# A hybrid encoder layer on eight cores: down weights in three transfers, a new placement of the middle stage, a later last scaling, roots ahead of the first weight loads

## The diff under test

- Start: the loads of the gate/up weights move behind the first roots in GpSimd's order (weight 0 waits for input tile 1, weights 1 to 3 for input tile 4); the squares of tiles 1 and 3 go to VectorE; ScalarE does a one-element tanh first.
- Each block of down weights comes in three transfers of up to two chunks, 2.1 units apart in the order.
- A hosted middle stage is placed by a weight for each unit (0.15 for a carried down, 0.45 for a down, columns/512 for a gate or an up) in place of one place per unit.
- The final scaling of a tile moves from 1.1 to 3.1 units behind its last down, its store from 1.5 to 3.2.

```diff
-    for n in range(4):
-        yield ("load_gu", n)
     for t in range(6):
         if t < 5:
             yield ("sq", t, 0)
-            yield ("rstd", t, 0)
+        if t == 1:
+            yield ("load_gu", 0)
         if t > 0:
+            yield ("rstd", t - 1, 0)
             yield ("xn", t - 1, 0)
             yield ("flip", t - 1, 0)
+    for n in range(1, 4):
+        yield ("load_gu", n)
...
             if u[0] == "down" and u[3] == pass_tiles(u[1])[-1] and u[4] == 1:
-                places.append((x + 0.1, ("load_wd", u[1] * 4 + u[2] + 1)))
+                places += [(x + 0.1 + 2.1 * part, ("load_wd", u[1] * 4 + u[2] + 1, part)) for part in range(3)]
             if u[0] == "down" and u[2] == 3 and u[4] == 1 and PASSES[u[1]][0] == 1:
                 t = u[3]
-                places += [(x + 0.5, ("sq", t, 3)), (x + 1.0, ("rstd", t, 3)), (x + 1.1, ("final", t)),
-                           (x + 1.5, ("store", t))]
+                places += [(x + 0.5, ("sq", t, 3)), (x + 1.0, ("rstd", t, 3)), (x + 3.1, ("final", t)),
+                           (x + 3.2, ("store", t))]
...
             steps = mid_steps(p, 1 <= p <= 6)
             last = max(x for x, _ in steps)
-            first = 0.0 if 1 <= p <= 6 else 4.5
-            scale = (len(fills) - 2.0 - first) / last
-            places += [(first + x * scale, st) for x, st in steps]
+            room = [0.0]
+            for u in fills[:-2]:
+                if u[0] == "down":
+                    w = 0.15 if u[1] < s else 0.45
+                else:
+                    w = pass_groups(s)[u[3]][1] / 512
+                room.append(room[-1] + w)
+            first = room[0] if 1 <= p <= 6 else room[4] + 0.1
+            for x, st in steps:
+                w = first + (room[-1] - 0.001 - first) * x / last
+                k = max(i for i in range(len(room)) if room[i] <= w)
+                places.append((k + (w - room[k]) / (room[k + 1] - room[k]) - 0.001, st))
...
+        def square_on_dve(t, use):
+            return use == 0 and t in (1, 3)
...
+            e.wait_ge(power_set, 1)
+            e.activation(out=RD[:, 0, 0:1], in_=POWER[:], func=AF.Tanh).then_inc(table_in, 1)
...
+                elif kind == "sq" and square_on_dve(*s[1:]):
+                    _, t, use = s
+                    e.wait_ge(*rows_ready(t, use))
...
+                    e.scalar_tensor_tensor(out=HID[:, 0:2, 0:512], in0=rows(t, use).rearrange("p (a b) -> p a b", a=2),
+                                           scalar=1.0 / D, in1=rows(t, use).rearrange("p (a b) -> p a b", a=2),
+                                           op0=ALU.mult, op1=ALU.mult,
+                                           accum_out=SS[:, use, t:t + 1]).then_inc(summed_dve, 1)
...
                     if n < 4:
-                        e.wait_ge(h_first[n], 16)
+                        e.wait_ge(h_first[1 if n == 0 else 4], 16)
...
-                    n = s[1]
-                    chunks = BLOCKS[n % 4]
-                    if n > 0:
+                    _, n, part = s
+                    chunks = BLOCKS[n % 4][2 * part:2 * part + 2]
+                    if n > 0 and part == 0:
                         e.wait_ge(*full(*last_down(n - 1)))
...
-                    e.dma_start(out=WD[:, 0:len(chunks), :],
+                    e.dma_start(out=WD[:, 2 * part:2 * part + len(chunks), :],
```

More of the change, by code:

```diff
@@ L199, in order @@
         if s == 0:
-            places += [(8.2, ("load_wd", 0)), (60.2, ("load_const", 0)), (84.2, ("load_const", 3)), (96.2, ("load_const", 1))]
+            places += [(8.2, ("load_wd", 0, 0)), (12.2, ("load_wd", 0, 1)), (16.2, ("load_wd", 0, 2)), (60.2, ("load_const", 0)), (84.2, ("load_const", 3)), (96.2, ("load_const", 1))]
         if s == 1:
@@ L360, in build_program @@
         recast = sem("recast")
-        mask_in, gain_in = sem("mask_in"), sem("gain_in")
+        mask_in, gain_in, table_in = sem("mask_in"), sem("gain_in"), sem("table_in")
         id_in, small_in, tables_in, win_in, wout_in, pool_in = [
             sem(n) for n in ("id_in", "small_in", "tables_in", "win_in", "wout_in", "pool_in")]
+        summed_dve = sem("summed_dve")
         power_set, summed, eased, rooted, normed = [sem(n) for n in ("power_set", "summed", "eased", "rooted", "normed")]
@@ L404, in wd_ready @@
             k = len([m for m in range(n + 1) if wd_cast_load(*divmod(m, 4)) == cast])
-            return wd_cast if cast else wd_in, 16 * k
+            return wd_cast if cast else wd_in, 48 * k
         def wd_stored(n):
@@ L438, in rows, with summed_by @@
             return XS[:, xs_tiles.index(t) % 2, :] if use == 0 and t >= HS else H[:, t % HS, :]
+        def square_on_dve(t, use):
+            return use == 0 and t in (1, 3)
+        sq_of = {False: [s for s in STEPS if s[0] == "sq" and not square_on_dve(*s[1:])],
+                 True: [s for s in STEPS if s[0] == "sq" and square_on_dve(*s[1:])]}
+        def summed_by(t, use):
+            dve = square_on_dve(t, use)
+            return summed_dve if dve else summed, sq_of[dve].index(("sq", t, use)) + 1
         def flip_to(t, use):
@@ L605, in scalar_program @@
                                  scale=0.5).then_inc(tanh_done, 1)
-                elif kind == "sq":
+                elif kind == "sq" and not square_on_dve(*s[1:]):
                     _, t, use = s
                     e.wait_ge(*rows_ready(t, use))
-                    if nth(*s) > 1:
-                        e.wait_ge(summed, nth(*s) - 1)
+                    if summed_by(t, use)[1] > 1:
+                        e.wait_ge(summed, summed_by(t, use)[1] - 1)
                     e.activation(out=JUNK[:], in_=rows(t, use), func=AF.Square, scale=1.0 / 32.0,
@@ L700, in vector_program @@
                                            op1=ALU.add).then_inc(psum_free[bank(*s)], 1)
+                elif kind == "sq" and square_on_dve(*s[1:]):
+                    _, t, use = s
+                    e.wait_ge(*rows_ready(t, use))
+                    if summed_by(t, use)[1] > 1:
+                        e.wait_ge(summed_dve, summed_by(t, use)[1] - 1)
+                    e.scalar_tensor_tensor(out=HID[:, 0:2, 0:512], in0=rows(t, use).rearrange("p (a b) -> p a b", a=2),
+                                           scalar=1.0 / D, in1=rows(t, use).rearrange("p (a b) -> p a b", a=2),
+                                           op0=ALU.mult, op1=ALU.mult,
+                                           accum_out=SS[:, use, t:t + 1]).then_inc(summed_dve, 1)
                 elif kind == "flip":
@@ L749, in vector_program @@
                     e.wait_ge(exp_done, 2 * nth("score", t, 3))
+                    e.wait_ge(table_in, 1)
                     e.reciprocal(out=RD[:, t % 2, :], in_=DEN[:, t % 2, :]).then_inc(rden_done, 1)
@@ L820, in pool_program @@
                     _, t, use = s
-                    e.wait_ge(summed, nth("sq", t, use))
+                    e.wait_ge(*summed_by(t, use))
                     e.tensor_scalar(out=SS[:, use, t:t + 1], in0=SS[:, use, t:t + 1], scalar1=1e-6, scalar2=None,
@@ L868, in sync_program @@
                 elif kind == "load_wd" and s[1] < 4 * NPASS and not wd_cast_load(*divmod(s[1], 4)):
-                    n = s[1]
+                    _, n, part = s
                     ps, blk = divmod(n, 4)
[L871 to L877, removed]
+                    chunks = BLOCKS[blk][2 * part:2 * part + 2]
+                    rs = slice(chunks[0] * 128, (chunks[-1] + 1) * 128)
+                    if part == 0:
+                        e.wait_ge(*full(*last_down(n - 1)))
+                        if wd_keep(*divmod(n - 1, 4)):
+                            e.wait_ge(*wd_stored(n - 1))
+                        if PASSES[ps][0] == 0 and ps <= 5:
+                            e.wait_ge(*wd_stored((1 if blk < 2 else 3) * 4 + blk))
+                    e.dma_start(out=WD[:, 2 * part:2 * part + len(chunks), :],
                                 in_=wd_b[PASSES[ps][0]][rs, :].rearrange("(c p) n -> p c n", p=128)).then_inc(wd_in, 16)
```

## What the kernel has to compute

```python
def rms_norm(x, g):
    y = x * lax.rsqrt(jnp.mean(x * x, axis=-1, keepdims=True) + EPS)
    return y * g

def swiglu(x, w_gate, w_up, w_down):
    return (jax.nn.silu(x @ w_gate) * (x @ w_up)) @ w_down

# x: (8, 4096, 1024) float32, D_FF = 2816, DEPTH = 1
h = x
for l in range(DEPTH):
    h = h + 0.5 * swiglu(rms_norm(h, ffn1_norm[l]), ffn1_w_gate[l], ffn1_w_up[l], ffn1_w_down[l])
    u = rms_norm(h, mix_norm[l]) @ w_in[l]
    q, k, v, pc = jnp.split(u, [512, 640, 768], axis=-1)
    # partial rotary on q and k; 8 query heads, 2 key heads, head size 64
    a = window_attention(q, k, v, sink_logits[l])          # 128 tokens to either side, a sink per head
    p = multiscale_pool(pc, pool_w[l], pool_scale[l])      # centred means over 2, 4, 8, 16 tokens
    h = h + jnp.concatenate([a, p], axis=-1) @ w_out[l]
    h = h + 0.5 * swiglu(rms_norm(h, ffn2_norm[l]), ffn2_w_gate[l], ffn2_w_up[l], ffn2_w_down[l])
return rms_norm(h, final_norm)
```

## Baseline

| | |
|---|---|
| time, median of 3 runs | 2486.76 us (fastest 2485.53) |
| the profiled execution: its own time | 2494.01 us |
| its span on the slowest core | 2492.5 us (eight cores: 2460.1 to 2492.5) |
| TensorE busy | 2316.4 us, 93% |
| VectorE, ScalarE, GpSimd busy | 1379.2, 805.8, 237.7 us |
| chain that ended last | TensorE 73%, DMA 13%, issue 5%, VectorE 5%, ScalarE 3% |
| moved by DMA | 366.03 MB, mean 147 GB/s |

### One profiled run, no edit

One profiled execution on the slowest core, in us unless ns is written; L12 is line 12 of the kernel. 1 busy time (PEld: TensorE's weight loads), 2 busy tenths in 40 slices (PEclk: granted clock), 3 DMA queues, 4 the chain that ended last, 5 costly groups with the idle time before them and its releaser, 6 DMA issues.

```text
span 2492.5 us, 39253 instructions; the slowest of 8 cores (2460.1 to 2492.5 us)
## 1 busy us (share of the span) xinstructions
PE 2316.4 (93%) x12708; PEld 1124.7 (45%) x12708; DVE 1379.2 (55%) x2381; ACT 805.8 (32%) x1541; POOL 237.7 (10%) x485
## 2 busy tenths in 40 slices
PE   5997999899989999799999999999999989999996
PEld 3553444344434444344444444444444435544442
DVE  2444664466644556346664566645665456656544
ACT  2122441134412344123442144312442125434311
POOL 1111011111111100001000010000000010000100
PEclk9998999999999999899999999999999989999998
DMA  8899557877888798645235443344424453332442
GB/s 145 147 167 227 112 97 127 153 200 169 153 194 157 186 200 128 200 148 195 89 110 171 151 153 113 126 163 149 161 90 158 147 174 102 127 111 98 148 141 88
DMA packets 120052, 366.03 MB, mean 147 GB/s; under 512 B 9584, under 2 KB 10096, under 8 KB 119280
## 3 DMA queue, kind: packets, MB, share of 16 engines
q0 software_dynamic: 40896, 138.82, 29.4%
q1 hardware_dynamic: 78960, 224.70, 27.9%
HBM read 425.22 MB, written 51.38 MB: 191 GB/s over the span
## 4 chain that ended last, share of the span: by engine, by line
PE 73%; DMA 13%; issue 5%; DVE 5%; ACT 3%; POOL 1%; DVEq 0%; SPq 0%; ACTq 0%; POOLq 0%
PE ps L469 40%; PE ps L481 19%; DMA WGU<-wgu 6%; PE ps L504 5%; PE ps L590 3%; DMA WGU<-wgu1b 3%; DMA H<-x 2%; PE ps L492 2%; DMA wd1b<-WD 1%; PE ps L538 1%; ACT JUNK L611 1%; DMA wgu1b<-WGU 1%; DVE H L699 1%; PE ps L526 1%; DVE SC L739 1%
## 5 line engine op out<-in xcount | busy, mean ns | idle before, releaser
L469 PE MATMUL ps<-XNT,WGU 128*128 128x512 bf16 (+2 forms) x5984 | 1296.1, 372 | 48.7 <-DMA WGU<-wgu 29.9
L469 PEld LDWEIGHTS ps<-XNT,WGU 128*128 128x128 bf16 x5984 | 580.1, 99 | 666.5 <-issue 99.5
L481 PE MATMUL ps<-WD,HID 128*128 128x512 bf16 x2816 | 649.3, 381 | 8.8 <-DMA WD<-wd 7.5
L604 ACT ACTIVATE TH<-ps 128x512 f32<-128x512 f32 (+1 forms) x374 | 213.0, 570 | 1037.6 <-PE ps L469 1037.3
L682 DVE SCALAR_TENSOR_TENSOR SG<-TH,ps 128x512 bf16<-128x512 f32 (+1 forms) x374 | 244.5, 654 | 488.6 <-ACT TH L604 487.5
L699 DVE SCALAR_TENSOR_TENSOR H<-ps,H 128x512 f32<-128x512 f32 x512 | 349.4, 689 | 222.6 <-PE ps L481 213.4
L481 PEld LDWEIGHTS ps<-WD,HID 128*128 128x128 bf16 x2816 | 266.7, 98 | 324.3 <-issue 30.1
L687 DVE TENSOR_TENSOR HID<-ps,SG 128x512 bf16<-128x512 f32 (+1 forms) x374 | 246.9, 660 | 179.5 <-PE ps L469 161.1
L649 ACT ACTIVATE P<-SC,NM 128x385 bf16<-128x385 f32 (+1 forms) x256 | 154.2, 605 | 199.1 <-DVE NM L744 198.6
L504 PE MATMUL ps<-WIN,XNTB 128*128 128x288 bf16 (+2 forms) x768 | 154.8, 346 | 17.6 <-DVE XNTB L704 17.6
L822 POOL TENSOR_SCALAR SS<-SS 128x1 f32<-128x1 f32 x128 | 31.0, 242 | 1467.1 <-ACT JUNK L611 1465.3
(11 more groups left out here) (56 smaller groups left out, 999.9 us busy)
## 6 DMA issues: line engine op xcount, KB each, us to landing
WGU<-wgu2b SPq DMA_DIRECT2D x138, 512.0 KB, 3.5
WGU<-wgu1b SPq DMA_DIRECT2D x121, 512.0 KB, 4.0
WGU<-wgu POOLq DMA_DIRECT2D x93, 512.0 KB, 9.8
WD<-wd2b SPq DMA_DIRECT2D x13, 1536.0 KB, 7.6
WD<-wd1b SPq DMA_DIRECT2D x12, 1536.0 KB, 10.7
out<-H POOLq DMA_DIRECT2D x32, 512.0 KB, 4.6
WD<-wd2b SPq DMA_DIRECT2D x12, 1280.0 KB, 6.1
H<-x POOLq DMA_DIRECT2D x27, 512.0 KB, 7.6
```

The costliest lines, as they stand in the source:

```text
L469: i = e.matmul(out=PS[bank(*s)][:, 0:nn], lhsT=w[:, 0 if kind == "gate" else 1, k, :], rhs=XNT[ps % 2][:, k, o:o + nn], start=(k == 0), st ...
L481: i = e.matmul(out=PS[bank(*s)][:], lhsT=HID[:, hid_slot(ps, c), li * 128:(li + 1) * 128], rhs=WD[:, ci, nh * 512:(nh + 1) * 512], start=( ...
L604: e.activation(out=TH[:, k % 2, 0:nn], in_=PS[bank(*s)][:, 0:nn], func=AF.Tanh, scale=0.5).then_inc(tanh_done, 1)
```

## On the chip

New time over old: 0.9935, so faster.

The changed kernel takes 2473.43 us (median of 20 runs) against 2488.47 us of the kernel before in the same comparison. The ratio of the two is 0.9935, 95% interval [0.9915, 0.9956]: 0.65% less, about 16 us. In some runs of every kernel the cores of a die are granted a lower clock and take some per cent longer; the ratios leave these runs out, the two medians above do not.

The account below looks back on a forecast made before the run. The prediction took the tensor engine as the bound, busy 2316.4 of 2492.5 us. Gains of 3 (start), 7 (pass 1), 4 (other passes) and 5 (end) sum to 19 us, giving about 2468 us, range 2444 to 2487.

Parts of the forecast that it names:

- The sum: Whole run: gains of 3 + 7 + 4 + 5 = 19 us, about 2468 us, faster by 0.8%.
- Start: Before the first gate matmul: it starts about 7 us earlier, but later weights 1 to 3 leave 3 us.
- Down weights in three transfers: Down weight loads: gate weights pass between the pieces, making the start's weight waits less bad; no gain of its own counted.
- The hole in pass 1: Pass 1, carried downs: moving the first middle tile's flip behind them takes most of about 15 us; 7 us after weight waits.
- Other passes: Remaining passes: steps wider in downs, closer in gates and ups; some flip waits for normalised rows go: 4 us.
- strongest way to be slower: Gates and ups: denser steps overload VectorE, each middle tile adds about a microsecond, weights late: 2500 us; chance of slower 0.03.
- End: Last tiles: scaling one tile later stops holding VectorE until the root; eviction gaps shrink from 4.41 to about 2.7 us: 5 us.

## Review

### Why the prediction was right in its sum and wrong in most of its terms

The main cause of the measured gain is that the last scaling of a tile stands one tile behind its root, so that VectorE no longer stands waiting for the root. Made alone on the kernel before, this gives a ratio of 0.9925 [0.9902, 0.9948], or 18.6 us; the whole change gives 0.9935 [0.9915, 0.9956], or 16 us. With it alone put back, the changed kernel takes 1.0116 [1.0087, 1.0146], longer than before. So the other three parts lose 29 us without the later scaling, and beside it they change nothing that the intervals show.

Put back one at a time, with the rest of the change in place, the down weights in one transfer cost 12 us, and the old placement of the middle stage takes 18 us off passes 7 to 14 and adds some 19 us to pass 5. The start moves the first gate by 4 us, of which the time of the run shows nothing clear (0.9955 with the start put back, against 0.9935). The parts act on one another, so these sizes do not add up to the 16 us.

- **The sum**, 19 us less and 2468 us, against 16 us less and 2473 us: right, within the range, and in good part by luck. The terms were 3 (start), 7 (a hole in pass 1), 4 (other passes) and 5 (end). Of these the second did not come and the third came with the wrong sign; what made up for them are the fourth, several times larger than stated, and the down weights, which had been put at nothing.
- **Start, 3 us.** It said that the first gate comes 7 us earlier and that 4 us of it return as waits for weights. At the first gate it is about that size, but by another way. The first gate matmul came 4 us earlier, not 7: the flips of tiles 3 and 4 made TensorE wait 3.65 us behind tile 3's square, which VectorE took up only at 17.68 us. Two lines of the changed kernel:

```profile
17.68 1.22 DVE L732 SCALAR_TENSOR_TENSOR HID<-H 128x1024 bf16<-128x1024 f32 x1
...
21.39 2.15 PE L515 MATMUL ps<-IDB,XN 128*128 128x128 bf16 x16 [3.65 <-ACT XN L645]
```

 No part of the 4 us was seen given back (with the start alone put back, passes 0 to 2 took 366.4 us against 366.0), but cores differ there by more than that, so it is not shown that the 4 us last.
- **Down weights in three transfers, 0 us.** This term was missed: the text said that they let gate weights pass between them, but counted that only as making the start less bad. With one transfer for each block put back, the kernel loses 12 us (ratio 0.9983 against 0.9935), and gates wait 21 to 31 us for cast weights, by core, instead of 5 to 14. Passes 0, 2 and 4, which host no middle stage, take 402.9 us in sum instead of 387.0: a block of down weights ahead of the gate weights in the queue is a wait of the gates there.
- **The hole in pass 1, 7 us.** It said that the new placement puts a flip behind the carried downs and so takes most of a hole of 15 us. Wrong step: "The flip of the first middle tile stalls the tensor engine among the carried downs". That flip lies there, but waited only 0.4 us. The carried downs of pass 1 lie 3 to 20 us into it; the hole lies some 57 to 68 us into it (61 to 73 after the change), among downs of its own first block, and it stayed (TensorE busy 25.4 of 40 us before, 28.0 after). What it waits for is GpSimd. GpSimd walks its list in order, and a weight load in it waits until the buffer's contents have been stored to HBM; the root of a later middle tile stands behind that load, though the square that it needs was done 11 us earlier. GpSimd's instructions in the kernel before, in that stretch (start, us, [idle before, released by]):

```profile
244.71 0.53 POOL L791 DMA_DIRECT2D WGU<-wgu  x1 [11.08 <-DMA wgu1b<-WGU]
245.31 0.22 POOL L822 TENSOR_SCALAR SS<-SS 128x1 f32<-128x1 f32 x1
245.67 0.57 POOL L825 TENSOR_TENSOR RS<-SS,POWER 128x1 f32<-128x1 f32 x1
```

 and in the changed kernel, with ScalarE's scaling that waited 14.13 us for the root:

```profile
238.26 0.53 POOL L827 DMA_DIRECT2D WGU<-wgu  x1 [19.91 <-DMA wgu1b<-WGU]
238.87 0.22 POOL L858 TENSOR_SCALAR SS<-SS 128x1 f32<-128x1 f32 x1
239.24 0.57 POOL L861 TENSOR_TENSOR RS<-SS,POWER 128x1 f32<-128x1 f32 x1 [0.15 <-POOL SS L858]
...
239.90 1.15 ACT L645 ACTIVATE XN<-H,RS 128x1024 bf16<-128x1024 f32 x1 [14.13 <-POOL RS L861]
```

 The change leaves that order of load and root as it was. A kernel with that root ahead of that load was not tried, so how much of the hole would go with it is not shown. A busy share of a stretch and a guess at which flip it is were taken for a chain; the idle time before the root would have named it.
- **Other passes, a gain of 4 us.** It said that steps spaced wider in the downs and closer in gates and ups take some waits of flips away. Wrong sign. The new placement alone costs 18 us in passes 7, 9, 11, 13 and 14 (866.7 us, and 848.3 us with it put back). The prediction named this as its strongest way to be slower, with waits for scores; the waits that grew are others. In pass 9 TensorE waits 9.1 us, against 5.3 us with the later scaling on the old placement: projections wait 2.9 us instead of 1.2 for rows that VectorE evicts, the attention product 1.5 us where it did not wait, flips 4.1 us instead of 3.2, and scores 0.6 us instead of 0.9. That this is because steps now stand closer together in gates and ups than their chains take is likely but not shown. The new placement is not a pure loss: with three transfers and the old placement, the last third of a block of down weights in pass 5 lands up to 40 us after its issue, beside long copies, and pass 5 takes 212 instead of 193.5 us (medians of the cores); with the new placement in that pass alone it takes 196 us. Why the order moves those transfers was not found.
- **End, 5 us.** It said that the scaling holds VectorE until the root, so that the last evictions stand 4.4 us apart, and that one tile later three such gaps shrink. Right mechanism, sized too small, since it was counted for the last three gaps only. The stretch behind the last gate gave 6 us (20.0 to 14.0 us from the last product to the last scaling). But the scaling stood before VectorE's evictions in every pass behind a pass of the second layer: VectorE idled 42.4 us before 27 of the 32 scalings, and 3.9 us after the change. With the late scaling alone, pass 13 is 5.6 us shorter, passes 9 and 11 by 1.3 to 1.4 us, and the last by 10.8 us, of which some 5 us are gates near its start that no longer wait for VectorE. In passes 9 and 13 part of that is clock: in pass 9 the waits did not shrink, but the granted clock, which stood at 1.2 GHz for 3.4 us after a 2.8 us wait for VectorE, no longer falls. Under the new placement it matters more still: without the late scaling passes 7, 9, 11 and 13 take 4 to 6 us more each.

### What to carry to other kernels

When a helper step on an in-order engine waits for a short chain elsewhere, count its idle time over all its occurrences, not only where it ends the run: 42.4 us of VectorE were in the trace of the kernel before, on one line. Before a hole is credited to a change, follow the chain back from its end to the instruction that released it. And a bundle of four parts with a small gain can hide a part that gives all of it and another that gives some of it back; putting parts back one at a time, pass by pass, separates them.

### What the runs showed of the hardware

The eight cores came in pairs. In the executions of the two kernels and of all experiments that the ratios rest on, one core of each pair 0-1, 2-3, 4-5, 6-7 took 8 to 50 us longer than its partner, mostly about 20, and which one changed from run to run; the reported time is that of the losers. With the placement put back, the kernel whose pass 5 is short of transfers, the gap was 35 to 50 us (four cores of its profiled execution):

```profile
core 0: 2477.8 us, clock 0.976
core 1: 2430.1 us, clock 0.986
core 2: 2438.6 us, clock 0.983
core 3: 2478.3 us, clock 0.976
```

The differences lie in passes 0 to 5: in the changed kernel, passes 7 to 15 agree within 2 us on all complete cores, while pass 5 alone runs from 188.8 to 200.2 us. That the partners compete for memory is not shown by these runs; the Trainium skill, "HBM Reference", section "Specifications (TRN2)", says that the two cores of a domain share its bandwidth, and the pairs here would agree with it.
